# Encoder trunk on one core: the sums of the final norm as 128 tokens x 9 columns, its weights applied per tile on ScalarE

### Which function is being tuned?

```
def rmsnorm(x, g):
    xf = x.astype(jnp.float32)
    y = xf * lax.rsqrt(jnp.mean(xf * xf, axis=-1, keepdims=True) + EPS)
    return (y * g.astype(jnp.float32)).astype(x.dtype)

def sq_relu_ffn(x, g, w1, w2):
    h = jax.nn.relu(rmsnorm(x, g) @ w1)
    return (h * h) @ w2
...
        xp = xp + sq_relu_ffn(xp, norm_ffn_g[l], w_ff1[l], w_ff2[l])
        xs = xs + sq_relu_ffn(xs, norm_ffn_g[l], w_ff1[l], w_ff2[l])
    y_prompt = rmsnorm(xp, norm_out_g)
    y_sample = rmsnorm(xs, norm_out_g)
```

### What does the change do?

The final norm alone is changed; everything up to the last chunk of the last MLP stays.

- In the last chunk the squares are scaled by 1/1024 under the root (`D ** -0.5`), and ScalarE multiplies each tile of `x` by its norm weights right after its square. The last tile is added, squared and scaled in three pieces of 384 tokens, and its squares are not added to `ssq`.
- TensorE takes 128 x 128 pieces of `ssq` (the first seven tiles' squares) and then of the last tile's squares as weights against one column of ones: 2 x 9 matmuls of one column, whose results lie as 128 tokens x 9 columns. VectorE adds the two groups, ScalarE takes the root and VectorE the reciprocal of 128 x 9.
- VectorE multiplies the identity by these columns into diagonals of 128 x 384, three times; ones times the diagonals on TensorE spreads the factors over all partitions, in PSUM. ScalarE copies them to `rbc` in SBUF.
- VectorE forms five tiles of the output with the PSUM operand, GpSimd three with `rbc`. SyncE issues the stores of the five, ScalarE those of the three.

```diff
--- before.py
+++ after.py
@@ -71,7 +71,7 @@
 
 FC = 8
 FK = 4
-POOL_Y = 2
+POOL_Y = 3
 
 
 U_IN0, U_OUT0, U_FF0 = 0, 14, 22
@@ -297,6 +297,7 @@
         cs_out = [sem(f"m_cs_out{s}") for s in range(NCS)]
         qx_done, kwm_done, csc_done, csu_done, cp_out, mix_out = [sem("m_" + n) for n in (
             "qx", "kwm", "sample_delta", "sample_state", "prompt_out", "mix_out")]
+        mean9, root9, rstd9 = [mid[:, 3 * T + 16 * n:3 * T + 16 * n + T // P] for n in range(3)]
         gact_own = sem("gates_act_own")
         mneg_out, mneg_in, masked = sem("mneg_out"), sem("mneg_in"), sem("mneg_masked")
         v_turned, v_copied, qss_done = sem("v_turned"), sem("v_copied"), sem("qss_done")
@@ -304,6 +305,7 @@
         piece_done, piece_out = sem("piece_done"), sem("piece_out")
         back_high, back_split = sem("back_high"), sem("back_split")
         mix_back = [sem(f"mix_back{h}") for h in range(MH)]
+        diagonal, rstd_done, rstd_copied = [sem("end_" + n) for n in ("diagonal", "rstd", "rstd_copied")]
         y_done, y_pool, y_scaled, y_out = sem("y_done"), sem("y_pool"), sem("y_scaled"), sem("y_out")
 
         block = es.enter_context(nc.Block())
@@ -419,6 +421,9 @@
                 for s in range(2):
                     load(2 * i + s, s, 2 * i + (s - 1))
             load(N_UNITS - 1, 0, N_UNITS - 2)
+            for k in range(KT - POOL_Y):
+                sp.wait_ge(y_done, k + 1)
+                sp.dma_start(t["y"][k], x[:, k, :]).then_inc(y_out, 16)
 
 
 
@@ -548,8 +553,9 @@
                     split(u % 2, i + (u // 2 + 1), 2 * i + (u + 1), 2 * i + (B_OUT1 + s + 1))
             ff(U_FF1, B_FF1)
 
-            pool.wait_ge(rbc_done, 5)
+            pool.wait_ge(rstd_copied, NT)
             for k in range(KT - POOL_Y, KT):
+                pool.wait_ge(y_scaled, k + 1)
                 nc.gpsimd.tensor_tensor(x[:, k, :], x[:, k, :], rbc[:, :], ALU.mult).then_inc(y_pool, 1)
 
 
@@ -1001,7 +1007,21 @@
                 u, b = U_OUT1 + j, B_OUT1 + j
                 unit(u % 2, u + 1, b, b - 1, heads_split if j == 0 else None, last_use=j == 7)
             ff(U_FF1, B_FF1, 3 * KT + 2, (AX_R3, 3))
-            token_sums(AX_R4, 4)
+
+            pe.wait_ge(ssq_done, 5 * KT - 1)
+            for part, src in enumerate((ssq, hid)):
+                if part == 1:
+                    pe.wait_ge(aux_read, AX_R4 + 1)
+                for n in range(T // P):
+                    if part == 1 and n % NT == 0:
+                        pe.wait_ge(sq_done, 5 * KT - 1 + n // NT + 1)
+                    c = T // P * part + n
+                    r = mm(psum[:, 6, c:c + 1], src[:, P * n:P * (n + 1)], ones[:, 0:1], start=True, stop=True)
+                r.then_inc(aux_done, 1)
+            pe.wait_ge(evicted, B_END - 1)
+            for i in range(NT):
+                pe.wait_ge(diagonal, i + 1)
+                mm(out3(B_END)[:, i, :], ones, sq[:, tok(i)], start=True, stop=True).then_inc(rstd_done, 1)
 
 
 
@@ -1072,6 +1092,12 @@
                 for j in range(FK):
                     up(FC - 1, j)
                 for k in range(KT):
+                    if last and k == KT - 1:
+                        dve.wait_ge(block_done, B_END)
+                        for i in range(NT):
+                            V.tensor_tensor(x[:, k, tok(i)], out3(B_END - 1)[:, i, :], x[:, k, tok(i)], ALU.add)\
+                                .then_inc(evicted, 1)
+                        continue
                     residual(b0 + FK + k, 12 * (FC - 1) + (b0 + FK + k + 1), k)
                     if not last:
                         rest(m, k, (m if m < 3 else m + 1) * KT + k + 1)
@@ -1521,10 +1547,23 @@
             ff(B_FF1, 4, True)
 
 
-            token_scale(AX_R4, 4)
+            dve.wait_ge(aux_done, AX_R4 + 1)
+            V.tensor_scalar(mean9, psum[:, 6, 0:T // P], 1.0, EPS, ALU.mult, ALU.add).then_inc(aux_read, 1)
+            dve.wait_ge(aux_done, AX_R4 + 2)
+            dve.wait_ge(aux_read, AX_R4 + 1)
+            V.tensor_tensor(mean9, psum[:, 6, T // P:2 * (T // P)], mean9, ALU.add).then_inc(rsum_done, 1)
+            dve.wait_ge(rbc_done, 5)
+            V.reciprocal(rstd9, root9).then_inc(rsum_done, 1)
+            dve.wait_ge(rsum_done, 6)
+            for i in range(NT):
+                n = TN // P
+                V.tensor_tensor(sq[:, tok(i)].rearrange("p (a b) -> p a b", a=n), ident.unsqueeze(1).to_broadcast([P, n, P]),
+                                rstd9[:, n * i:n * (i + 1)].unsqueeze(2).to_broadcast([P, n, P]), ALU.mult)\
+                    .then_inc(diagonal, 1)
+            dve.wait_ge(rstd_copied, NT)
             for k in range(KT - POOL_Y):
-                V.scalar_tensor_tensor(out=x[:, k, :], in0=x[:, k, :], scalar=gain(4, k), in1=rbc[:, :],
-                                       op0=ALU.mult, op1=ALU.mult).then_inc(y_done, 1)
+                dve.wait_ge(y_scaled, k + 1)
+                V.tensor_tensor(by3(x[:, k, :]), out3(B_END), by3(x[:, k, :]), ALU.mult).then_inc(y_done, 1)
 
 
 
@@ -1542,7 +1581,7 @@
                 n = KT * m + k
                 if n >= 2:
                     act.wait_ge(ssq_done, n - 1)
-                A((sq, hid)[k % 2], x[:, k, :], ACT.Square).then_inc(sq_done, 1)
+                A((sq, hid)[k % 2], x[:, k, :], ACT.Square, scale=1.0 if m < 4 else D ** -0.5).then_inc(sq_done, 1)
 
             def root(m):
                 act.wait_ge(rsum_done, m + 1)
@@ -1560,10 +1599,23 @@
                     for j in range(FK):
                         up(c, j)
                 for k in range(KT):
-                    act.wait_ge(evicted, 12 * (FC - 1) + (b0 + FK + k + 1))
-                    if not last:
-                        high_part(m, k)
-                    square(m, k)
+                    if last and k == KT - 1:
+                        act.wait_ge(ssq_done, 5 * KT - 2)
+                        for i in range(NT):
+                            act.wait_ge(evicted, B_END - 1 + i + 1)
+                            A(hid[:, tok(i)], x[:, k, tok(i)], ACT.Square, scale=D ** -0.5).then_inc(sq_done, 1)
+                    else:
+                        act.wait_ge(evicted, 12 * (FC - 1) + (b0 + FK + k + 1))
+                        if not last:
+                            high_part(m, k)
+                        square(m, k)
+                    if last and k < KT - 1:
+                        A(x[:, k, :], x[:, k, :], ACT.Copy, scale=gain(4, k)).then_inc(y_scaled, 1)
+                    if last and k == KT - 1:
+                        act.wait_ge(sq_done, 5 * KT - 1 + NT)
+                        for i in range(NT):
+                            r = A(x[:, k, tok(i)], x[:, k, tok(i)], ACT.Copy, scale=gain(4, k))
+                        r.then_inc(y_scaled, 1)
                     if not last:
                         dma(t["x_spill"][k], x[:, k, :]).then_inc(spilled, 16)
 
@@ -1946,16 +1998,14 @@
             ff(B_FF1, 4, True)
 
 
-            root(4)
-            for k in range(KT - POOL_Y):
-                act.wait_ge(y_done, k + 1)
-                dma(t["y"][k], x[:, k, :]).then_inc(y_out, 16)
+            act.wait_ge(rsum_done, 5)
+            A(root9, mean9, ACT.Sqrt).then_inc(rbc_done, 1)
+            for i in range(NT):
+                act.wait_ge(rstd_done, i + 1)
+                A(rbc[:, tok(i)], out3(B_END)[:, i, :], ACT.Copy).then_inc(rstd_copied, 1)
             for i in range(POOL_Y):
-                k = KT - POOL_Y + i
                 act.wait_ge(y_pool, i + 1)
-                A(x[:, k, :], x[:, k, :], ACT.Copy, scale=gain(4, k)).then_inc(y_scaled, 1)
-                act.wait_ge(y_scaled, i + 1)
-                dma(t["y"][k], x[:, k, :]).then_inc(y_out, 16)
+                dma(t["y"][KT - POOL_Y + i], x[:, KT - POOL_Y + i, :]).then_inc(y_out, 16)
             act.wait_ge(y_out, 16 * KT)
             act.wait_ge(g_out, 16)
 
```

### Where does the old version spend its time?

One profiled execution on the slowest core, in us unless ns is written; L12 is line 12 of the kernel. 1 busy time (PEld: TensorE's weight loads), 2 busy tenths in 40 slices (PEclk: granted clock), 3 DMA queues, 4 the chain that ended last, 5 costly groups with the idle time before them and its releaser, 6 DMA issues.

```text
span 2908.0 us, 39590 instructions
## 1 busy us (share of the span) xinstructions
PE 2795.7 (96%) x15799; PEld 2709.9 (93%) x15799; DVE 1076.5 (37%) x1476; ACT 541.0 (19%) x937; POOL 821.0 (28%) x584
## 2 busy tenths in 40 slices
PE   7999989999999999999899999989999999999995
PEld 7997769999999999999889898979999999999995
DVE  5127743422222221246645454552522222222225
ACT  3113631200110010022322314141201100100011
POOL 6542002322222222223122221342222222222231
PEclk9999979999999999999999999999999999999997
DMA  6321021111111111121233241432111111111111
GB/s 186 70 58 30 0 75 44 37 44 43 43 43 37 42 43 43 44 92 54 50 99 47 69 79 51 91 113 98 44 44 42 37 43 40 46 43 39 41 44 65
DMA packets 107099, 163.97 MB, mean 56 GB/s; under 512 B 55564, under 2 KB 66828, under 8 KB 106240
## 3 DMA queue, kind: packets, MB, share of 16 engines
q1 hardware_dynamic: 32368, 100.72, 12.5%
q10 hardware_dynamic: 74368, 60.93, 7.3%
q0 software_dynamic: 272, 0.98, 0.1%
HBM read 132.81 MB, written 24.49 MB: 54 GB/s over the span
## 4 chain that ended last, share of the span: by engine, by line
PE 84%; issue 9%; DVE 3%; POOL 2%; ACT 1%; DMA 0%; ACTq 0%; DVEq 0%; POOLq 0%
PE psum L572 76%; PE psum L671 2%; PE psum L794 1%; PE psum L599 1%; POOL w_lo L438 1%; PE psum L752 1%; PE psum L770 1%; POOL mid L522 1%; POOL w_hi L435 0%; PE psum L892 0%; DVE mid L1032 0%; DVE low L1526 0%; DVE a_lo L1169 0%; POOL mid L512 0%; PE psum L851 0%
## 5 line engine op out<-in xcount | busy, mean ns | idle before, releaser
L435 POOL TENSOR_SCALAR w_hi<-w_raw 128x1024 fp32r<-128x1024 f32 x191 | 204.5, 1071 | 1765.6 <-PE psum L572 1555.7
L572 PE MATMUL psum<-a_hi,w_hi 128*128 128x384 f32 x2808 | 655.4, 341 | 36.6 <-DVE a_lo L1020 16.9
L572 PE MATMUL psum<-a_lo,w_hi 128*128 128x384 f32 x2808 | 642.9, 336 | 0.0
L572 PE MATMUL psum<-a_hi,w_lo 128*128 128x384 f32 x2808 | 642.3, 336 | 0.0
L572 PEld LDWEIGHTS psum<-a_hi,w_hi 128*128 128x128 f32 x2808 | 502.0, 190 | 45.9 <-issue 22.8
L572 PEld LDWEIGHTS psum<-a_hi,w_lo 128*128 128x128 f32 x2808 | 505.1, 189 | 0.0
L572 PEld LDWEIGHTS psum<-a_lo,w_hi 128*128 128x128 f32 x2808 | 504.9, 189 | 0.0
L438 POOL TENSOR_TENSOR w_lo<-w_raw,w_hi 128x1024 fp32r<-128x1024 f32 x191 | 460.9, 2413 | 15.9
L1054 DVE TENSOR_TENSOR low<-psum,low 128x1152 f32<-128x1152 f32 x144 | 195.5, 1358 | 634.0 <-PE psum L572 633.9
L572 PE MATMUL psum<-h_hi,w_lo 128*128 128x384 f32 x1536 | 348.5, 334 | 0.0
L572 PE MATMUL psum<-h_hi,w_hi 128*128 128x384 f32 x1536 | 348.5, 334 | 0.0
(11 more groups left out here) (217 smaller groups left out, 2264.8 us busy)
## 6 DMA issues: line engine op xcount, KB each, us to landing
w_raw<-in_wall SPq DMA_DIRECT2D x191, 512.0 KB, 3.6
low<-in_x ACTq DMA_DIRECT2D x16, 576.0 KB, 9.0
high<-in_mem_in ACTq DMA_DIRECT2D x32, 257.0 KB, 4.7
out_mem_s<-high ACTq DMA_DIRECT2D x32, 257.0 KB, 3.1
out_x_spill<-low ACTq DMA_DIRECT2D x8, 576.0 KB, 2.7
low<-out_x_spill ACTq DMA_DIRECT2D x8, 576.0 KB, 7.0
out_y<-low ACTq DMA_DIRECT2D x8, 576.0 KB, 2.8
out_mix_spill<-mid ACTq DMA_DIRECT2D x3, 1152.0 KB, 5.4
```

The lines of the kernel that those rows point to most:

```text
L435: nc.gpsimd.tensor_scalar(w_hi[:, s, :], w_raw[:, s, :], 1.0, 1.0, ALU.mult, ALU.mult)\
L572: r = mm(psum[:, z + i, 0:TN], w[:, s, k * P:(k + 1) * P], a[:, kk, tok(i)], start=first and n == 0, stop=last and n == 2)
```

### What were the times without the change?

| what | value |
|---|---|
| time, median of 3 runs | 2906.19 us (2901.15 to 2909.29) |
| the profiled execution's own time | 2909.79 us |
| its span | 2908.0 us |
| TensorE busy | 2795.7 us (96%) |
| last product with weights ends (window to 2871.1 us at granted clock 1.00) | 2871.2 us |
| last issue of a store of `y`, 0.34 us | starts at 2904.84 us |
| stores of `y`: 8 of 576 KB, median from issue to landing | 2.8 us |
| DMA rate while several stores are under way, from 2897 us on | mostly 399 to 447 GB/s |
| L1054, VectorE add of PSUM and SBUF, 128 x 1152, 144 times | 1345 / 1358 / 1359 ns (least / median / most) |
| L904, four 128-column fp32 matmul records with weights of their own, at full clock | 0.61 us together |
| L438, GpSimd tensor_tensor 128 x 1024, 191 times, mean | 2413 ns |
| L1670, ScalarE copy with a scale per channel, 128 x 384, mean | 695 ns |
| L1457, VectorE reciprocal of 128 x 1, mean | 164 ns |

### What was predicted before the run?

TensorE was taken to bound the kernel up to 2871.2 us, leaving only the last 37 us to gain. Products starting 6 us earlier plus 5.4 us from products and stores made 11.5 us less: 2894.7 us, range 2889 to 2900.

### Did it help?

Change in run time: -0.32%.

| | before | after |
|---|---|---|
| median of 8 runs each | 2904.73 us (2900.86 to 2909.29) | 2895.19 us (2890.57 to 2899.44) |
| ratio, 95% interval | | 0.9968 (0.9956 to 0.998) |
| profiled execution: own time, span | 2909.79, 2908.0 us | 2898.57, 2896.8 us |

The kernel became faster by 0.32% (0.2 to 0.44%), some 9.3 us by this ratio (the medians differ by 9.5). Executions of one kernel spread by about 9 us, as much as the gain. So the place of the gain is read from the traces. The mark there is the end of the last product with weights. It was at 2871.2 us in the trace of the kernel before and at 2870.2 us in that of the kernel after. What follows it, called the tail from here on, went from 36.8 to 26.6 us.

What follows compares the result with a forecast made beforehand.

Steps and rivals of the forecast that it cites:

- TensorE bounds the kernel up to the last product with weights, and the extra scaling fits into ScalarE's idle time: Up to 2871.2 us: TensorE bounds, unchanged; ScalarE's extra scaling, one 6.2 us pass per tile, fits its idle time.
- Products start 6 us earlier: Tail before the output products: smaller reciprocal and root, less added matmuls; start near 2882.5 instead of 2888.6 us.
- the second nine: Last tile's one-column matmuls: nine take 2 us, 4 at half clock; done at 2876 to 2877.5 us.
- VectorE and GpSimd hinder each other with SBUF operands, and a PSUM operand frees them: Output products: VectorE's, 2209 ns in the mean before, need 1.36 us with PSUM; five done in 6.8 us.
- The prediction's witness: Support for the PSUM operand: VectorE never over 1.36 us in 144 adds beside GpSimd.
- Then the stores bound, 14 us: Products' start to end: 4.72 MB at 425 GB/s, 11.1 us, from 2 us in, 0.7 after; 14 instead of 19.4.
- The feared case, small matmuls that do not overlap, 0.87 us for each record: Tail's 36 small records cost 31 us without overlap, time about 2920 us; chance of slower 0.04.

### Why was the prediction right, and where a term was off?

The prediction was about 2894.7 us, 11.5 us under before, within 2889 to 2900. Measured were 2895.19 us and a ratio of 0.9968 (0.9956 to 0.998), 9.3 us less. In the traces the tail behind the last product with weights shrank from 36.8 to 26.6 us, by 10.2. That the forecast time lies only 0.5 us off is in part luck: the gain was put 2.2 us too high, and the kernel before, from which it was subtracted, had a median of 2906.19 us in three runs and of 2904.73 in the eight that count.

**The main cause.** The gain that the traces show lies in this tail and has two halves of about 5 us that add. The output products start 12.2 us after the last product with weights in place of 17.4, because a reciprocal of 7.4 us and a root of 1.2 us over 128 x 1152 became 0.2 us each over 128 x 9. And from their start to the end it takes 14.35 us in place of 19.4. With the new sums alone the two parts were 12.3 and 19.3 us. With the new products and stores alone they were 16.4 and 14.3; of the 1.0 us between 16.4 and 17.4 a higher granted clock under the matmuls with ones is the reason (they took 3.21 us and not 4.22), and not the change.

**"TensorE bounds the kernel up to the last product with weights, and the extra scaling fits into ScalarE's idle time": right.** From 2700 to 2871 us TensorE was busy for 171.00 of 171.00 us at granted clock 1.00 after the change, although ScalarE's busy time in that window rose from 21.7 to 29.7 us. The last product with weights ended at 2871.2 us before and at 2870.2 after.

**"Products start 6 us earlier": 5.2, a little too much.** The parts, from the trace of the changed kernel, with what was said in brackets: nine one-column matmuls with fp32 weights 2.06 us at full clock (2); the second nine 3.90 us (2 to 4); from the add to the first diagonal 1.3 (1.2); spreading 4.18 (4.2); last copy 0.49 (0.5). The start stood at 11.3 us after the last product with weights and was 12.2. The mis-sized term is the second nine with the waits around it. Its end was put at 4.8 to 6.3 us after the last product with weights, and the sum took about the middle, between the two clocks; it came at 6.1, as the clock had fallen to 0.50 by 1 us into it. The rest of the 0.9 us is small steps between the operations and rounding. The same instructions took 2.17 us in an execution in which the clock was still 1.00. So this term alone moves by 1.7 us from one execution to the next.

**"VectorE and GpSimd hinder each other with SBUF operands, and a PSUM operand frees them": right.** Before, with both reading the factors from SBUF, VectorE's products took 2209 ns in the mean (two of 3.87 and 3.76 us beside GpSimd's, then four of 1.41 after GpSimd had finished) and GpSimd's 3168. In the changed kernel they took 1349 and 2612. The prediction's witness was 144 VectorE additions with a PSUM operand, none over 1.36 us; 78 of them ran while GpSimd was busy, so it holds, though not with the full number. The changed kernel with only VectorE's operand put back to SBUF took 2796 and 3739, and 17.2 us from the start of the products to the end where it had taken 14.35. So with the rest in place this operand is worth 2.8 of the 5.05 us. The other 2.2 are the rest of that half: weights applied ahead, a third tile on GpSimd, five stores issued by SyncE. These were not taken apart. The trace of the kernel before shows one wait that they remove: the last two stores each waited for a scaling of 1.25 us on ScalarE, which could begin only after all six other stores had been issued. In its timeline these are the issues and scalings on ScalarE:

```profile
2892.50 9.34 ACTq L1952 DMA_DIRECT2D out_y<-low  x6
2901.88 1.25 ACT L1956 ACTIVATE low<-low,cols 128x1152 f32<-128x1152 f32 x1 [13.32 <-DVE low L1526]
2903.17 0.34 ACTq L1958 DMA_DIRECT2D out_y<-low  x1
2903.55 1.25 ACT L1956 ACTIVATE low<-low,cols 128x1152 f32<-128x1152 f32 x1 [0.42 <-ACT low L1956]
2904.84 0.34 ACTq L1958 DMA_DIRECT2D out_y<-low  x1
```

So its last store was issued 16.2 us after the start of the products at 2888.60. With only the operand put back to SBUF it was issued 13.7 us after it, directly behind VectorE's last product.

The Trainium skill, page "SBUF — State Buffer", section "Who interferes with whom", says that a VectorE operation on two tensors has GpSimd's reads against it when both inputs are in SBUF. By the Trainium skill, same page, section "Summary: rules for kernel authors", the second one to issue is then blocked until the first has finished. The traces agree on both, but for which of two that start together is the first. In the run with the SBUF operand VectorE's first product took 1.36 us, GpSimd's first, begun 0.04 us behind it, 3.78, and VectorE's second 3.76. In the kernel before VectorE's first product also began 0.04 us ahead of GpSimd's, and yet it was the one that waited: 3.87 us against GpSimd's 2.61. Its chain of waits from the start of the products on:

```profile
2888.60 3.87 DVE low L1526
2892.47 3.68 DVEq L138
2896.15 5.33 DVE low L1526 x4
```

That is why its first store was issued only 3.90 us after the start of the products, and 1.39 us after it in the other two.

**"Then the stores bound, 14 us": right, 14.35.** (Its terms, 2, 11.1 and 0.7, make 13.8.) The stores ran mostly at 414 to 427 GB/s and without a break from the first one on. 4.72 MB at 425 GB/s are 11.1 us. The chain of waits names GpSimd's products last, because nothing is computed behind them, but they ended 7.8 us after the start. With only half of each of VectorE's five tiles stored, and the same products, the end came 2.6 us sooner, which rules out that reading. The Trainium skill, page "DMA: Bandwidth & Descriptors", section "Where 436 GB/s comes from", gives 435 GB/s as the ceiling of the ports between the DMA engines and SBUF, and about 358 GB/s per core as what binds between HBM and SBUF. The stores here, from SBUF to HBM, ran mostly at 414 to 427 GB/s. The measurement decides: they were above the figure for HBM and close to the ceiling of the ports. What it is that holds them at this rate, no run here shows.

**The feared case, small matmuls that do not overlap, 0.87 us for each record:** it did not come. Eighteen records took 2.06 us at full clock and 3.90 at half, 0.11 and 0.22 us each.

Why are 10.2 us in the traces only 9.3 in the times? The two agree within the interval (5.8 to 12.8 us). In six traces (the kernels before and after and four variants of them) the last product with weights ended anywhere from 2863.7 to 2871.4 us, with the program up to there the same but for ScalarE's scaling. Differences of a few us in the end time say nothing alone; the halves were told apart by the length of the tail and its parts, each from one trace. By their times against the kernel before, the new sums alone gave 8.5 us and the new products and stores alone 6.7, together more than the whole, so the times do not divide the gain.

### What carries over to other kernels?

Behind the last matmul with weights nothing hides an operation that the next one waits for: here each counted in full. A per-token value that is repeated over 128 partitions is best turned so that tokens lie on partitions before slow operations are done on it, even at the price of small matmuls and of spreading it again (here 5.2 us net). If VectorE and GpSimd both have to read two tensors from SBUF at the same time, giving VectorE one of them in PSUM takes the conflict away. Once such a stage is as fast as its stores, as here, fewer bytes shorten it though the products take as long as before. That faster products would not, and that an earlier first store would, follows from this but was not run.

### What did the runs show of the hardware that was not expected?

TensorE's clock fell from 1.00 to 0.50 while it worked on one-column matmuls with hardly a gap: busy 0.82 and 1.00 us in two windows of 1 us in which the granted clock was 0.66 and 0.50. Ahead of them it had worked at full clock, on matmuls of 384 columns and then on the first nine of one column, which ended 0.27 us before the second nine began. Here the clock fell although the profile had TensorE busy. When it fell differed between executions of the same instructions: within about 1 us of the start of the second nine in one, only after their end in another. With a clock that was also back near full ahead of the products in the second, that moved their start by 2.35 us (12.25 and 9.9 us after the last product with weights).

VectorE and GpSimd, started within 0.04 us of each other on two SBUF operands each, did not always take their turns in the same order: GpSimd went first in the kernel before, VectorE in the changed kernel with the SBUF operand. In the kernel before VectorE's operation also multiplied by a scalar per channel, and in the kernel with only the new sums, which kept that operation, GpSimd went first again (VectorE's first product took 3.87 us). Whether the kind of operation decides it, no run shows.
